# Moving the final RMSNorm and the output stores into the last FFN group's down-projection, with the norm's scale factor kept in PSUM

## The chip, the cores and the metric

The kernel runs on the 8 cores of one Trainium2 chip. Each core works alone on half of one sequence (2048 tokens, with 128 tokens before them as a halo; the second half also runs through 1920 earlier tokens to get the recurrent state). No data passes between cores. The metric is the time on the device, in microseconds, of the slowest core.

## The reference

A two-layer decoder trunk on x of shape (4, 4096, 1024), all in float32:

```python
for i in range(DEPTH):                       # DEPTH = 2
    x = x + mixers[i](rmsnorm(x, mix_norms[i]), *mix_params[i])   # mLSTM, then short gated conv
    x = x + conv_ffn(rmsnorm(x, ffn_norms[i]), *ffn_params[i])
return rmsnorm(x, final_norm)

def rmsnorm(x, g):
    return x * lax.rsqrt(jnp.mean(x * x, axis=-1, keepdims=True) + EPS) * g

def conv_ffn(x, w_up, conv_w, conv_b, w_down):
    u = causal_dwconv(x @ w_up, conv_w, conv_b)      # width 3
    return (jax.nn.silu(u[..., :D_FF]) * u[..., D_FF:]) @ w_down   # D_FF = 2816
```

The part that the change moves is the last line of the trunk, `rmsnorm(x, final_norm)`, and the store of its result.

## The kernel before

The residual stream X stays in SBUF for the whole run as float32, features on partitions: 8 slices of 128 features, 2176 columns of tokens (128 of halo, 2048 of output). The program is a list of instructions for each engine, written in program order; every engine takes its own list strictly in that order. `Prog.add` derives the waits from named keys that an instruction reads or writes. For X the key is a block of 128 columns over all eight slices (`xkeys`, line 193): X0 to X16. An instruction that writes a block waits for all earlier readers of that block, stores too. A helper records each kind of operation, so all matmuls have line 240, all activations line 253, additions and products of two tensors line 256, `scalar_tensor_tensor` line 265 and all DMAs line 268.

The stages follow each other: the mLSTM mixer in chunks of 128 tokens, then three phases with the same frame (`proj_phase`, line 708, and `run_proj`, line 766): FFN of layer 0, short conv mixer, FFN of layer 1, and at the end the final norm (lines 867 to 878) and the stores (`dump_x`, line 698). A fence (line 62) ahead of each of these makes PE, ACT and DVE wait for the last instruction of every other engine.

`norm` (line 305) works on up to 512 columns: eight Squares on ACT into two alternating buffers, eight matmuls with a matrix of ones that sum them over the features into one PSUM bank, Ln and Exp on ACT that turn the sums into rstd, and eight `scalar_tensor_tensor` on DVE that write X times gain times rstd. `proj_phase` first runs it over five column ranges, all on bank 7, into the bf16 copy XN. 

`run_proj` then walks over groups of blocks of 128 hidden features (five groups in an FFN, the last with four blocks) and, in each, over five tiles of columns, `OUT_RANGES` (line 26): 124 to 535, 535 to 946, 946 to 1357, 1357 to 1768, 1768 to 2176. `up(g,k)` computes, for each block, gate and value (16 matmuls into two of banks 0 to 3), the width-3 convolution (two Identity on ACT, four `scalar_tensor_tensor` on DVE), Silu on ACT and the product on DVE. `down(g,k)` multiplies with the down weights, eight output slices in turn over banks 4 to 7, and DVE adds each into X (line 256). The order is up(g,k), then down of the tile before it: in the last group up(4,1), down(4,0), up(4,2), down(4,1), up(4,3), down(4,2), up(4,4), down(4,3), down(4,4). The weights of a group come by DMA from the POOL queue into one of two slots; the last group's are asked for a group ahead.

After the last down the final norm runs over four ranges of 512 columns on banks 0 and 1 in turn, in place in X, each followed by the store of its range from the SP queue.

Of the kernel before, what the change touches and what calls it, by code (L numbers as in the profile page):

```python
# [9 lines left out]
AF = mybir.ActivationFunctionType  # L10
ALU = mybir.AluOpType
# [15 lines left out]
XN0 = 120  # L27
XNW = XW - XN0

V_G = 0  # L30
# [162 lines left out]
def xkeys(c0, c1):  # L193
    return ["X%d" % c for c in range(c0 // 128, (c1 - 1) // 128 + 1)]


def build_program(upto=5):
# [21 lines left out]
    with ExitStack() as st:  # L219
        P = Prog(nc, st)  # L220
# [24 lines left out]
        def ACT(out, in_, func, reads, writes, scale=None, bias=None, accum_out=None):  # L245
            kw = {}
            if scale is not None:
                kw["scale"] = scale
            if bias is not None:
                kw["bias"] = bias  # L250
            if accum_out is not None:
                kw["accum_out"] = accum_out
            P.add("act", lambda e: e.activation(out=out, in_=in_, func=func, **kw), reads, writes)  # L253
# [10 lines left out]
        def STT(out, in0, scalar, in1, op0, op1, reads, writes):  # L264
            P.add("dve", lambda e: e.scalar_tensor_tensor(out=out, in0=in0, scalar=scalar, in1=in1, op0=op0, op1=op1), reads, writes)  # L265

        def DMA(eng, out, in_, reads, writes, sem):
            P.add(eng, lambda e: e.dma_start(out=out, in_=in_), reads, writes, dma_sem=sem)
# [36 lines left out]
        def norm(src_fn, n, gcol, dst_fn, rkeys, wkeys, ssbank, sskey, sqs, lnv, rstd):  # L305
            for kc in range(KC):
                sq = sqs[kc % 2][:, 0:n]
                ACT(sq, src_fn(kc), AF.Square, rkeys, ["sq%d" % (kc % 2)])
                MM(ssbank[:, 0:n], ones_bf[:], sq, kc == 0, kc == KC - 1, ["sq%d" % (kc % 2), "ones_bf"], [sskey])
            ACT(lnv[:, 0:n], ssbank[:, 0:n], AF.Ln, [sskey], ["lnv"], scale=1.0 / D, bias=EPS)  # L310
            ACT(rstd[:, 0:n], lnv[:, 0:n], AF.Exp, ["lnv"], ["rstd"], scale=-0.5)
            for kc in range(KC):
                STT(dst_fn(kc), src_fn(kc), vec[:, gcol + kc:gcol + kc + 1], rstd[:, 0:n], ALU.mult, ALU.mult,
                    list(rkeys) + ["rstd", "vec"], wkeys)

        sqs = [bB.get(512), bB.get(512)]
        lnv = bF.get(512)
# [380 lines left out]
        def dump_x():  # L698
            yv = kview(y)
            for k in range(4):  # L700
                c0 = 128 + 512 * k
                DMA("sp", yv[:, :, 512 * k:512 * k + 512], X[:, :, c0:c0 + 512], xkeys(c0, c0 + 512), [], "yout")
# [5 lines left out]
        def proj_phase(kind, layer, gcol, first_xn):  # L708
            P.set_fence()
            bF.reset()  # L710
            bB.reset()
            sqs2 = [bB.get(512), bB.get(512)]
            lnv2 = bF.get(512)
            rstd2 = bF.get(512)
            if kind == "ffn":
                ag = [bF.get(TW), bF.get(TW)]
                av = [bF.get(TW), bF.get(TW)]
                sg = [bB.get(TW), bB.get(TW)]
                NBMAX = 5
                grp = FFN_GROUPS  # L720
            else:
                tc_ = [bF.get(TW), bF.get(TW)]
                cx = [bF.get(TW), bF.get(TW)]
                yy = [bF.get(TW), bF.get(TW)]
                NBMAX = 4
                grp = SC_GROUPS
            H = [bB.get(NBMAX * TW).rearrange("p (j n) -> p j n", j=NBMAX) for _ in range(2)]
            for k, (a, b) in enumerate(NORM_RANGES):
                wk = ["xn_t%d" % k] + (["xn0", "xn1", "ogT", "hsT"] if first_xn else [])
                norm(lambda kc, a=a, b=b: X[:, kc, a:b], b - a, gcol,  # L730
                     lambda kc, a=a, b=b: XN[:, kc, a - XN0:b - XN0], xkeys(a, b), wk, banks[7], "B7", sqs2, lnv2, rstd2)
            gstate = {}

            def load_w(gidx):
                b0, b1 = grp[gidx]
                nb = b1 - b0
                sl = gstate["slotbase"] + gidx
                s = slot[sl % 2]
                sk = ["slot0", "w_g", "w_k", "w_v", "w_q"] if sl % 2 == 0 else ["slot1a", "slot1b"]
                sem = "slot%d" % (sl % 2)  # L740
                if kind == "ffn":
                    wu = kview(w_up[layer])
                    g_ap = s[:, 0:KC * nb * 128].rearrange("p (k n) -> p k n", k=KC)
                    v_ap = s[:, KC * nb * 128:2 * KC * nb * 128].rearrange("p (k n) -> p k n", k=KC)
                    d_ap = s[:, 2 * KC * nb * 128:2 * KC * nb * 128 + nb * 1024].rearrange("p (j n) -> p j n", j=nb)
                    DMA("pool", g_ap, wu[:, :, b0 * 128:b1 * 128], [], sk, sem)
                    DMA("pool", v_ap, wu[:, :, DFF + b0 * 128:DFF + b1 * 128], [], sk, sem)
                    DMA("pool", d_ap, w_dn[layer][b0 * 128:b1 * 128, :].rearrange("(j p) n -> p j n", p=128), [], sk, sem)
                    return dict(parts=[g_ap, v_ap], down=d_ap, keys=sk, nb=nb, b0=b0)
                else:  # L750
                    wi = kview(w1_in)
                    aps = []
                    for part in range(3):
                        ap = s[:, part * KC * nb * 128:(part + 1) * KC * nb * 128].rearrange("p (k n) -> p k n", k=KC)
                        DMA("pool", ap, wi[:, :, part * D + b0 * 128:part * D + b1 * 128], [], sk, sem)
                        aps.append(ap)
                    d_ap = s[:, 3 * KC * nb * 128:3 * KC * nb * 128 + nb * 1024].rearrange("p (j n) -> p j n", j=nb)
                    DMA("pool", d_ap, w1_out[b0 * 128:b1 * 128, :].rearrange("(j p) n -> p j n", p=128), [], sk, sem)
                    return dict(parts=aps, down=d_ap, keys=sk, nb=nb, b0=b0)

            return dict(kind=kind, layer=layer, grp=grp, H=H, load_w=load_w, gstate=gstate,
                        bufs=(ag, av, sg) if kind == "ffn" else (tc_, cx, yy))

        slot_counter = [0]

        def run_proj(ph, preloaded=None):
            kind, layer, grp, H = ph["kind"], ph["layer"], ph["grp"], ph["H"]
            ph["gstate"]["slotbase"] = slot_counter[0]
            ng = len(grp)
# [60 lines left out]
            def down(gidx, k):  # L830
                P.lbl = "down(%s%d,%d,%d)" % (kind, layer, gidx, k)
                w = W[gidx]
                o0, o1 = OUT_RANGES[k]
                no = o1 - o0
                hb = H[(gidx * 5 + k) % 2]
                hkey = "H%d" % ((gidx * 5 + k) % 2)
                for dc in range(8):
                    bk = dnb[dcnt[0] % len(dnb)]
                    dcnt[0] += 1
                    for j in range(w["nb"]):  # L840
                        MM(banks[bk][:, 0:no], w["down"][:, j, dc * 128:(dc + 1) * 128], hb[:, j, 0:no],
                           j == 0, j == w["nb"] - 1, w["keys"] + [hkey], ["B%d" % bk])
                    TT(X[:, dc, o0:o1], X[:, dc, o0:o1], banks[bk][:, 0:no], ALU.add,
                       ["B%d" % bk] + xkeys(o0, o1), xkeys(o0, o1))

            seq = [(g, k) for g in range(ng) for k in range(5)]
            for idx, (g, k) in enumerate(seq):
                up(g, k)
                if idx > 0:
                    down(*seq[idx - 1])  # L850
                if k == 0 and g + 1 < ng and (g + 1) not in W:
                    W[g + 1] = ph["load_w"](g + 1)
            down(*seq[-1])
            slot_counter[0] += ng

        final_keys = ["yout"] + (["dbgout"] if (DBG and upto == 1) else [])
# [6 lines left out]
            run_proj(ph)  # L863
        if upto >= 4:
            ph = proj_phase("ffn", 1, V_G + 24, False)
            run_proj(ph)
        if upto >= 5:
            P.set_fence()
            bF.reset()
            bB.reset()  # L870
            sqs3 = [bB.get(512), bB.get(512)]
            lnv3 = bF.get(512)
            rstd3 = bF.get(512)
            for k in range(4):
                c0 = 128 + 512 * k
                norm(lambda kc, c0=c0: X[:, kc, c0:c0 + 512], 512, V_G + 32,
                     lambda kc, c0=c0: X[:, kc, c0:c0 + 512], xkeys(c0, c0 + 512), xkeys(c0, c0 + 512),
                     banks[k % 2], "B%d" % (k % 2), sqs3, lnv3, rstd3)
        dump_x()
        P.emit(final_waits=final_keys)  # L880
    nc._knames = P.names
    return nc
# [66 lines left out]
```

How the kernel before makes its waits and increments, by code:

```python
        def run(e, handle):  # L141
            waited = {}
            for ins in lists[e]:
                needs = {}
                for d in ins.deps:
                    if d.is_dma:
                        s, v = d.sem, d.semval
                    else:
                        s, v = engsem[d.eng], d.sigval
                    key = id(s)
                    if key not in needs or needs[key][1] < v:
                        needs[key] = (s, v)
                for key, (s, v) in needs.items():
                    if waited.get(key, 0) < v:
                        handle.wait_ge(s, v)
                        waited[key] = v
                inst = ins.fn(handle)
                try:
                    self.names[str(inst.ins.name)] = ins.lbl
                except Exception:
                    pass
                if ins.is_dma:
                    inst.then_inc(ins.sem, 16)
                elif ins.signals:
                    inst.then_inc(engsem[e], 1)
            if e == "sp":
                for k in final_waits:
                    ent = self.dma_sems[k]
                    handle.wait_ge(ent[0], ent[1])
```

## Time and profile before

| | us |
|---|---|
| median of the two runs | 2245.53 |
| the two runs | 2196.39, 2294.66 |
| the profiled execution | 2204.05 |
| its span on the slowest core (the eight: 2183.0 to 2202.5) | 2202.5 |

The profile is of one execution, taken on its slowest core. The page gives each engine's busy time as a share of the span; the timeline lists instructions in order of time, with the idle time of their engine before them and what ended it in brackets. "PE" is TensorE, "PEld" its weight loads, "DVE" VectorE, "ACT" ScalarE. The names in out<-in are those of the program: X the residual stream, CX the bf16 copy XN (and the mLSTM's buffers), SCF and SCB float32 and bf16 scratch, RA the weights, B a PSUM bank, vecs gains and biases.

### The profile page before, as it was taken

The page shows a single profiled execution, that of the slowest core. Times are in us where ns is not written, and L with a number is a line of the kernel's source. Part 1 is how long each engine was busy: PE and PEld are TensorE (multiplying, and loading weights), DVE is VectorE, ACT ScalarE, POOL GpSimd, SP SyncE. Part 2 cuts the span into 40 slices and gives each one's busy share as a digit, 9 for nine tenths or more (in the row PEclk, how much of TensorE's full clock was granted, in tenths as well). Part 3 has the DMA queues.
Part 4 walks back from the last instruction along what each step waited for, and adds up shares of the span by engine and source line. Part 5 has one row for each costly group of instructions (what it writes and reads, how often), then busy time and mean ns, then how long its engine had stood idle before and what let it go on. Part 6 is the DMA issues. An engine that isn't in the chain of part 4 may idle for free.

```text
span 2202.5 us, 30658 instructions; the slowest of 8 cores (2183.0 to 2202.5 us)
## 1 busy us (share of the span) xinstructions
PE 1793.1 (81%) x9528; PEld 912.6 (41%) x9580; DVE 1410.0 (64%) x2604; ACT 804.7 (37%) x1577; POOL 97.6 (4%) x113
## 2 busy tenths in 40 slices
PE   3477688888866898989888878888789989889884
PEld 1233443434432454544444424444235545444441
DVE  2254444343345888888888765555588888888885
ACT  1123353535454433433334251111344433333334
POOL 1202101010000000000000000000000000000000
PEclk9789888778986999999999969999889999999995
DMA  9811000000017003030305050040300211220004
GB/s 212 179 39 39 1 1 1 1 0 1 1 26 118 1 1 58 1 44 15 58 1 77 1 77 1 1 72 1 56 17 1 32 27 13 46 41 18 1 1 153
DMA packets 54238, 79.04 MB, mean 36 GB/s; under 512 B 1984, under 2 KB 33088, under 8 KB 54080
## 3 DMA queue, kind: packets, MB, share of 16 engines
q0 software_dynamic: 40272, 51.56, 15.6%
q1 hardware_dynamic: 13808, 25.52, 3.7%
q8 instruction: 81, 1.33, 0.2%
q14 instruction: 77, 0.63, 0.1%
HBM read 120.25 MB, written 8.39 MB: 58 GB/s over the span
## 4 chain that ended last, share of the span: by engine, by line
PE 45%; DVE 27%; issue 14%; ACT 8%; DMA 2%; another core or an unknown queue 2%; DVEq 1%; POOL 1%; ACTq 0%; POOLq 0%
PE B L240 44%; DVE SCF L265 16%; ACT SCF L253 5%; DVE CX L265 4%; ACT SCB L253 3%; DVE X L256 2%; DMA RA<-l_w_in 2%; DVE SCB L256 1%; DVEq L155 1%; DVE SCF L256 1%; PE B L243 1%; DVE CX L260 1%; POOL SCB L503 1%; DVE SCF L260 0%
## 5 line engine op out<-in xcount | busy, mean ns | idle before, releaser
L240 PE MATMUL B<-CX,RA 128*128 128x413 bf16 (+3 forms) x5107 | 940.1, 346 | 24.5 <-DVE CX L256 11.2
L240 PEld LDWEIGHTS B<-CX,RA 128*128 128x128 bf16 x5120 | 502.5, 99 | 449.5 <-issue 79.1
L265 DVE SCALAR_TENSOR_TENSOR SCF<-B,vecs,SCF 128x411 f32<-128x411 f32 (+1 forms) x880 | 550.2, 642 | 106.7 <-ACT SCF L253 59.2
L240 PE MATMUL B<-SCB,RA 128*128 128x411 bf16 (+1 forms) x2080 | 440.1, 371 | 138.8 <-DVE X L256 138.2
L253 ACT ACTIVATE SCF<-B,vecs 128x411 f32<-128x411 f32 (+1 forms) x440 | 293.6, 686 | 427.0 <-PE B L240 427.0
L256 DVE TENSOR_TENSOR X<-X,B 128x411 f32<-128x411 f32 (+3 forms) x520 | 303.4, 583 | 145.7 <-PE B L240 110.5
L240 PEld LDWEIGHTS B<-SCB,RA 128*128 128x128 bf16 x2080 | 211.8, 105 | 357.6 <-issue 242.0
L240 PE MATMUL B<-RA,CX 128*128 128x512 bf16 (+1 forms) x1122 | 259.3, 372 | 31.8 <-DVE CX L265 15.6
L253 ACT ACTIVATE SCB<-SCF 128x411 bf16<-128x411 f32 (+3 forms) x284 | 157.2, 564 | 305.8 <-DVE SCF L265 292.0
L265 DVE SCALAR_TENSOR_TENSOR CX<-X,vecs,SCF 128x411 bf16<-128x411 f32 (+5 forms) x192 | 128.5, 669 | 114.4 <-ACT SCF L253 99.0
L240 PE MATMUL B<-SCB,ones_bf 128*128 128x512 bf16 (+5 forms) x223 | 100.9, 474 | 111.6 <-ACT SCB L253 81.8
L253 ACT ACTIVATE SCF<-SCF 128x4 f32<-128x4 f32 (+6 forms) x238 | 88.0, 370 | 213.8 <-DVE SCF L256 122.0
L240 PEld LDWEIGHTS B<-RA,CX 128*128 128x128 bf16 x1160 | 99.9, 106 | 139.1 <-issue 84.6
L256 DVE TENSOR_TENSOR SCB<-SCB,SCF 128x411 bf16<-128x411 bf16 (+1 forms) x220 | 129.5, 589 | 24.6 <-ACT SCB L253 1.6
L253 ACT ACTIVATE SCF<-B 128x512 f32<-128x512 f32 (+7 forms) x125 | 59.8, 479 | 183.8 <-PE B L240 161.4
L253 ACT ACTIVATE SCB<-X 128x411 bf16<-128x411 f32 (+3 forms) x160 | 82.0, 559 | 78.8 <-DVE X L256 47.3
L253 ACT ACTIVATE SCB<-B 128x512 bf16<-128x512 f32 (+2 forms) x149 | 78.8, 546 | 76.3 <-PE B L240 47.0
L240 PEld LDWEIGHTS B<-SCB,ones_bf 128*128 128x128 bf16 x224 | 23.0, 103 | 193.7 <-issue 192.3
L256 DVE TENSOR_TENSOR SCF<-SCF,B 128x4 f32<-128x4 f32 (+2 forms) x136 | 38.4, 282 | 92.6 <-PE B L240 84.4
L260 DVE TENSOR_SCALAR CX<-SCF,vecs 128x512 bf16<-128x512 f32 (+1 forms) x40 | 17.9, 446 | 103.8 <-ACT SCF L253 103.8
L265 DVE SCALAR_TENSOR_TENSOR SCF<-SCF,vecs 128x411 f32<-128x411 f32 (+1 forms) x80 | 51.7, 646 | 41.6 <-ACT SCF L253 37.0
L503 POOL TENSOR_TENSOR SCB<-X 128x512 bf16<-128x512 f32 (+2 forms) x64 | 58.8, 947 | 381.3 <-PE B L240 322.1
(40 smaller groups left out, 545.6 us busy)
## 6 DMA issues: line engine op xcount, KB each, us to landing
RA<-l_w_up POOLq DMA_DIRECT2D x12, 1024.0 KB, 14.3
RA<-l_w_up POOLq DMA_DIRECT2D x8, 1280.0 KB, 17.1
RA<-l_w_in POOLq DMA_DIRECT2D x8, 1024.0 KB, 20.0
X<-xm SPq DMA_DIRECT2D x4, 2048.0 KB, 28.1
y<-X SPq DMA_DIRECT2D x4, 2048.0 KB, 6.9
X<-xp SPq DMA_DIRECT2D x3, 2048.0 KB, 27.1
RA<-l_w_down POOLq DMA_DIRECT2D x6, 1024.0 KB, 21.4
RA<-l_w_down POOLq DMA_DIRECT2D x4, 1280.0 KB, 26.4
```

The source lines that it names most:

```text
L155: handle.wait_ge(s, v)
L240: P.add("pe", lambda e: e.matmul(out, lhsT=lhsT, rhs=rhs, start=start, stop=stop), reads, writes)
L243: P.add("pe", lambda e: e.transpose(out, in_, ident), list(reads) + ["cb"], writes)
L253: P.add("act", lambda e: e.activation(out=out, in_=in_, func=func, **kw), reads, writes)
L256: P.add("dve", lambda e: e.tensor_tensor(out=out, in0=in0, in1=in1, op=op), reads, writes)
L260: P.add("dve", lambda e: e.tensor_scalar(out=out, in0=in0, scalar1=s1, scalar2=None, op0=op0), reads, writes)
L265: P.add("dve", lambda e: e.scalar_tensor_tensor(out=out, in0=in0, scalar=scalar, in1=in1, op0=op0, op1=op1), reads, writes)
L503: P.add("pool", lambda e: e.tensor_tensor(out=sq, in0=xin, in1=xin, op=ALU.mult), rk, ["sq%d" % (kc % 2)])
```

## The change

Three edits. In `norm`, Exp writes rstd back into the PSUM bank that holds the sums, and the DVE scalings read it there; the rstd buffer in SBUF is no longer used by it. In `proj_phase` the five norms alternate between banks 6 and 7. The final norm leaves its place behind the fence: `run_proj` gets a function that is called after each down of the last group, and in the last FFN it runs the norm over that tile's columns in place in X, on bank 7 (which is also one of the banks of down), and issues the store of the tile on the SP queue. The five tiles are those of `OUT_RANGES`, the first cut to begin at column 128, instead of four ranges of 512. The fence ahead of the final norm and `dump_x` are gone. The order in the last group becomes up(4,1), down(4,0), final(0), up(4,2), down(4,1), final(1), up(4,3), down(4,2), final(2), up(4,4), down(4,3), final(3), down(4,4), final(4).

```diff
@@ norm
-            ACT(rstd[:, 0:n], lnv[:, 0:n], AF.Exp, ["lnv"], ["rstd"], scale=-0.5)
+            ACT(ssbank[:, 0:n], lnv[:, 0:n], AF.Exp, ["lnv"], [sskey], scale=-0.5)
             for kc in range(KC):
-                STT(dst_fn(kc), src_fn(kc), vec[:, gcol + kc:gcol + kc + 1], rstd[:, 0:n], ALU.mult, ALU.mult,
-                    list(rkeys) + ["rstd", "vec"], wkeys)
+                STT(dst_fn(kc), src_fn(kc), vec[:, gcol + kc:gcol + kc + 1], ssbank[:, 0:n], ALU.mult, ALU.mult,
+                    list(rkeys) + [sskey, "vec"], wkeys)
@@ proj_phase
-                     lambda kc, a=a, b=b: XN[:, kc, a - XN0:b - XN0], xkeys(a, b), wk, banks[7], "B7", sqs2, lnv2, rstd2)
+                     lambda kc, a=a, b=b: XN[:, kc, a - XN0:b - XN0], xkeys(a, b), wk, banks[6 + k % 2], "B%d" % (6 + k % 2),
+                     sqs2, lnv2, rstd2)
@@ run_proj
+            def down2(g, k):
+                down(g, k)
+                if after_last_down is not None and g == ng - 1:
+                    after_last_down(k)
+
             for idx, (g, k) in enumerate(seq):
                 up(g, k)
                 if idx > 0:
-                    down(*seq[idx - 1])
+                    down2(*seq[idx - 1])
...
-            down(*seq[-1])
+            down2(*seq[-1])
@@ build_program
-        if upto >= 5:
-            P.set_fence()
...
-            for k in range(4):
-                c0 = 128 + 512 * k
-                norm(lambda kc, c0=c0: X[:, kc, c0:c0 + 512], 512, V_G + 32,
-                     lambda kc, c0=c0: X[:, kc, c0:c0 + 512], xkeys(c0, c0 + 512), xkeys(c0, c0 + 512),
-                     banks[k % 2], "B%d" % (k % 2), sqs3, lnv3, rstd3)
-        dump_x()
+                def final_tile(k):
+                    P.lbl = "final(%d)" % k
+                    o0, o1 = OUT_RANGES[k]
+                    o0 = max(o0, 128)
+                    n = o1 - o0
+                    norm(lambda kc: X[:, kc, o0:o1], n, V_G + 32, lambda kc: X[:, kc, o0:o1],
+                         xkeys(o0, o1), xkeys(o0, o1), banks[7], "B7", sq_, ln_, rs_)
+                    DMA("sp", yv[:, :, o0 - 128:o1 - 128], X[:, :, o0:o1], xkeys(o0, o1), [], "yout")
+                run_proj(ph, after_last_down=final_tile)
```

## Rows read from the trace of the kernel before

**Rows 1.** The page's first line and its part 1: busy time and share.

```profile
span 2202.5 us, 30658 instructions; the slowest of 8 cores (2183.0 to 2202.5 us)
...
PE 1793.1 (81%) x9528; PEld 912.6 (41%) x9580; DVE 1410.0 (64%) x2604; ACT 804.7 (37%) x1577; POOL 97.6 (4%) x113
```

**Rows 2.** Timeline of DVE, last FFN group: start, length, instruction, idle before.

```profile
2083.22 5.39 DVE L256 TENSOR_TENSOR X<-X,B 128x411 f32<-128x411 f32 x8
2089.19 2.79 DVE L265 SCALAR_TENSOR_TENSOR SCF<-B,vecs,SCF 128x411 f32<-128x411 f32 x4 [0.57 <-ACT SCF L253]
2092.09 0.59 DVE L256 TENSOR_TENSOR SCB<-SCB,SCF 128x411 bf16<-128x411 bf16 x1
...
2102.49 4.01 DVE L256 TENSOR_TENSOR X<-X,B 128x411 f32<-128x411 f32 x6
...
2110.14 2.80 DVE L265 SCALAR_TENSOR_TENSOR SCF<-B,vecs,SCF 128x411 f32<-128x411 f32 x4 [1.54 <-ACT SCF L253]
...
2131.08 2.77 DVE L265 SCALAR_TENSOR_TENSOR SCF<-B,vecs,SCF 128x408 f32<-128x408 f32 x4 [1.52 <-ACT SCF L253]
...
2144.31 3.32 DVE L256 TENSOR_TENSOR X<-X,B 128x411 f32<-128x411 f32 x5
...
2152.94 3.31 DVE L256 TENSOR_TENSOR X<-X,B 128x408 f32<-128x408 f32 x5 [0.46 <-DVE X L256]
```

**Rows 3.** Timeline of PE in the same group.

```profile
2083.95 2.95 PE L240 MATMUL B<-SCB,RA 128*128 128x411 bf16 x16 [2.29 <-DVE X L256]
2086.73 11.36 PE L240 MATMUL B<-CX,RA 128*128 128x413 bf16 x64
```

**Rows 4.** Stretches at the first FFN's start: busy us, PEclk, DMA share, GB/s.

```profile
690.00:715.00 25.00, 14.62 (x32) 3.34 (x32) 19.75 (x31) 18.37 (x38) 0.00 (x0) 0.50 0.86 134
715.00:722.00 7.00, 7.00 (x32) 3.54 (x32) 5.46 (x9) 2.44 (x4) 0.00 (x0) 0.77 0.01 2
```

**Rows 5.** Timeline of the tail: final norm and stores.

```profile
2156.45 1.15 ACT L253 ACTIVATE SCB<-X 128x512 bf16<-128x512 f32 x2 [13.41 <-DVE X L256]
...
2165.46 6.74 DVE L265 SCALAR_TENSOR_TENSOR X<-X,vecs,SCF 128x512 f32<-128x512 f32 x8 [9.21 <-ACT SCF L253]
...
2188.50 6.74 DVE L265 SCALAR_TENSOR_TENSOR X<-X,vecs,SCF 128x512 f32<-128x512 f32 x8 [0.87 <-ACT SCF L253]
...
2195.31 0.37 SPq L268 DMA_DIRECT2D y<-X  x1
```

**Rows 6.** Timeline at the starts of the short conv stage and the last FFN.

```profile
1271.56 1.28 ACT L253 ACT_TABLE_LOAD   x1 [0.73 <-PE B L240]
1274.18 5.95 DVE L265 SCALAR_TENSOR_TENSOR CX<-X,vecs,SCF 128x415 bf16<-128x415 f32 x8 [8.38 <-ACT SCF L253]
...
1581.18 5.96 DVE L265 SCALAR_TENSOR_TENSOR CX<-X,vecs,SCF 128x415 bf16<-128x415 f32 x8 [6.77 <-ACT SCF L253]
```

**Rows 7.** Timeline at the start of the first FFN.

```profile
702.77 0.55 ACT L253 ACTIVATE SCF<-SCF 128x411 f32<-128x411 f32 x1 [0.15 <-DVE CX L265]
...
715.20 7.28 PE L240 MATMUL B<-CX,RA 128*128 128x413 bf16 x32
...
722.71 2.69 DVE L265 SCALAR_TENSOR_TENSOR SCF<-B,vecs,SCF 128x411 f32<-128x411 f32 x4
724.17 1.28 ACT L253 ACT_TABLE_LOAD   x1 [3.71 <-DVE SCF L265]
...
724.35 2.96 PE L240 MATMUL B<-CX,RA 128*128 128x413 bf16 x16 [1.88 <-DVE SCF L265]
...
726.19 0.59 DVE L256 TENSOR_TENSOR SCB<-SCB,SCF 128x411 bf16<-128x411 bf16 x1 [0.79 <-ACT SCB L253]
```

**Rows 8.** DMA issues: operation, count, KB each, median us from issue to landing.

```profile
y<-X SPq DMA_DIRECT2D x4, 2048.0 KB, 6.9
```

**Rows 9.** DVE groups by form: count, busy us, mean ns, idle before.

```profile
L265 DVE SCALAR_TENSOR_TENSOR SCF<-B,vecs,SCF 128x411 f32<-128x411 f32 x704 | 440.5, 642 | 85.1 <-ACT SCF L253 46.7 <-DVE SCF L265 1.8
...
L265 DVE SCALAR_TENSOR_TENSOR SCF<-SCF,vecs 128x411 f32<-128x411 f32 x64 | 41.4, 646 | 33.3 <-ACT SCF L253 29.7 <-DVE SCF L265 0.5
```

More of the change, by code:

```diff
@@ L759, in load_w, with run_proj @@
                     return dict(parts=aps, down=d_ap, keys=sk, nb=nb, b0=b0)
-            return dict(kind=kind, layer=layer, grp=grp, H=H, load_w=load_w, gstate=gstate,
+            return dict(kind=kind, layer=layer, grp=grp, H=H, load_w=load_w, gstate=gstate, nscr=(sqs2, lnv2, rstd2),
                         bufs=(ag, av, sg) if kind == "ffn" else (tc_, cx, yy))
         slot_counter = [0]
-        def run_proj(ph, preloaded=None):
+        def run_proj(ph, after_last_down=None):
             kind, layer, grp, H = ph["kind"], ph["layer"], ph["grp"], ph["H"]
@@ L865, in build_program @@
             ph = proj_phase("ffn", 1, V_G + 24, False)
-            run_proj(ph)
-        if upto >= 5:
-            P.set_fence()
[L869 to L873, printed above, removed]
-            for k in range(4):
-                c0 = 128 + 512 * k
-                norm(lambda kc, c0=c0: X[:, kc, c0:c0 + 512], 512, V_G + 32,
-                     lambda kc, c0=c0: X[:, kc, c0:c0 + 512], xkeys(c0, c0 + 512), xkeys(c0, c0 + 512),
-                     banks[k % 2], "B%d" % (k % 2), sqs3, lnv3, rstd3)
-        dump_x()
+            if upto >= 5:
+                sq_, ln_, rs_ = ph["nscr"]
+                yv = kview(y)
+                def final_tile(k):
[7 more added lines that the diff above has]
+                run_proj(ph, after_last_down=final_tile)
+            else:
+                run_proj(ph)
+        if upto < 5:
+            dump_x()
         P.emit(final_waits=final_keys)
```

## The prediction

> **What bounds the kernel now.** I read the page's parts first, then the timelines of DVE, PE and ACT around the last stage, then the same three engines at the starts of the other stages, because those starts hold the same RMSNorm that the change moves. TensorE is busy 1793.1 us and DVE 1410.0 us of the 2202.5 us span [rows 1], but these are averages. In the FFN stage a tile of four blocks is set by DVE: from one group of eight X additions to the next it is 19.3 us at first and 61.1 us for three tiles (2083.22 to 2144.31) [rows 2]; in the first of them the four convolution blocks are 13.3 us (2089.19 to 2102.49), the eight additions 5.4 to 6.1 us, and 0.57 us (1.54 and 1.52 in the next two) is DVE waiting for the first block of the next tile. PE needs 11.36 us for the 64 up matmuls and 2.95 us for each half of a down tile and stands idle 2.29 us in the middle of it, because the second half waits for DVE to empty banks [rows 3]. So whatever enters DVE's list or makes DVE wait in this stage is paid in full; PE has about 2 us to spare per tile.
>
> After the last addition (2152.94 + 3.31 = 2156.25) the tail begins: squares on ACT from 2156.45, the first of the four 512-column scalings on DVE 9.21 us after the last addition, the last one from 2188.50 to 2195.24, the last store issued at 2195.31, and the end at 2202.5 [rows 1, 5]. The tail is 46.25 us, 7.26 of it behind the last scaling.
>
> **What the change does to it, part by part.** I add along DVE, from the additions of down(4,0) on. The span before is 2202.5 us and the execution's own time 2204.05, so 1.55 us lie around it.
>
> *Norms inside the last group, k = 0, 1, 2.* In the lists, final(k) stands between down(4,k) and up(4,k+2). The squares name all X blocks of the tile, so they begin after its last addition; DVE's next instruction after that addition is the scaling, which needs rstd; the convolution of up(4,k+2) is queued behind the scaling on DVE, its Identity behind Ln and Exp on ACT, its matmuls behind the eight reductions on PE. Nothing covers DVE while the norm's chain runs. The chain's length from last addition to first scaling stands in the rows: 8.38 us with 415 columns where Silu's table has to be exchanged for Ln's, 6.77 us where it need not [rows 6], 9.21 us with 512 columns and the exchange [rows 5]. Between 415 and 512 that is 0.0086 us a column, so 411 columns take 8.35 us. The eight scalings took 5.96 us with 415 columns [rows 6] and 6.74 with 512 [rows 5]; I take 5.9. Going back to Silu costs the next tile a table load: in the first FFN the load took 1.28 us and DVE idled 0.79 us for the first gated product [rows 7]; I take 0.7, since 0.1 passes there in any block (2092.09 [rows 2]). That makes 14.95 us a tile. Of the idle times before, 0.57 + 1.54 + 1.52 = 3.63 us disappear, because PE and ACT prepare block 0 while DVE scales. Three tiles: 3 x 14.95 - 3.63 = **+41.2 us**.
>
> The clock: in the reductions of a norm PE is thinly used and the granted clock was 0.50 from 690 to 715, that is 1.2 GHz; the 32 up matmuls after it took 7.28 us [rows 4, 7], where 32 take 5.7 us at full clock (half of 11.36) [rows 3]. The clock in that stretch was 0.77, so it had come back inside it. ACT had its sums 2.6 us before the scaling (load at 1271.56, scaling at 1274.18 [rows 6]), so PE is free at 8.35 - 2.6 = 5.7 us; 5.7 + 7.28 = 13.0 us, while block 2 can only start when DVE has emptied the first bank, 1.64 us into the convolution (722.71 to the next matmuls at 724.35 [rows 7]), at 8.35 + 5.9 + 1.64 = 15.9 us. So I cost the low clock at nothing; the cover is those 2.9 us. Without it (all 64 matmuls at half speed, about 22 us) PE ends at 27.7, some 3.6 us too late for the last block, whose convolution would have ended at 14.25 + 14.0, and the second half of down at half speed adds 1.5: 5.1 us a tile, 15 us for three.
>
> *Norm 3 and the shared block.* final(3) stands between down(4,3) and down(4,4), with no convolution between: 8.35 + 5.9 = 14.25 us. It also issues the store of tile 3, which reads block X13 (columns 1664 to 1791); the additions of down(4,4) write X13, so DVE waits until that store has landed. Stores 0 to 2 share blocks with the next tile too, but there 13.3 us of convolution lie between and cover the 6.9 us of a store [rows 8]. Store 3 holds 1644 KB against 2048: 5.6 us if all of it goes with the bytes, 7.0 if none; I take 6.7 with issue and wait. After that wait both addition groups go at the slow pace of 6.1 us (2102.49 to 2110.14 - 1.54 [rows 2]), 12.2 against 11.94 us now. Sum 14.25 + 6.7 + 0.3 = **+21.2 us**.
>
> *Tail.* What is left after the last addition is one norm of 408 columns, with Ln's table still in place: 6.7 us, scalings 5.9, store 6.7 (5.8 to 7.3 by the same argument): 19.3 against 46.25 us, **-26.95 us**. The fence and the 4 x 512 cut go with the old tail and cost nothing of their own.
>
> *rstd in PSUM, two banks.* The first edit keeps rstd in the bank of the sums, the second alternates banks 6 and 7 at the stage starts. It frees Exp of the wait for the scalings of the norm before: 0.15 us in the row shown [rows 7], four norms a stage, three stages: **-1.8 us**. Each bank is needed again two norms later, after its scalings have ended. Whether a scaling is dearer with rstd in PSUM, no row shows; the same instruction on 411 columns took 646 ns with all operands in SBUF and 642 ns with one in PSUM [rows 9], so I take no difference; the bound from these rows is 4 ns either way, under 0.2 us on the 40 scalings of the final norm. Exp into PSUM is not in the trace either; into SBUF it took 0.55 us [rows 7], and I take the same, with half of that either way as bounds: five times on the path, 1.4 us. The Trainium skill (VectorE: DVE Perf Modes, section The TRN2 errata) gives a VectorE operation with its source in PSUM 62 cycles more than one in SBUF; by that the final norm's scalings would cost an estimated 2.6 us more and the time would be 2240. The rows above show no such step, so the sum goes by them.
>
> Sum: 41.2 + 21.2 - 26.95 - 1.8 = +33.7 us; 2204.05 + 33.7 = **2238 us**, 1.5% slower. The median shown, 2245.53, is of two runs at 2196.39 and 2294.66; the profiled execution lies by the lower.
>
> **Rivals.**
> *PE stays at the low clock through the up tiles.* +15 us on top: 2253. For it: each tile then starts behind eight thin microseconds. Against: in the first FFN the clock came back within 32 matmuls [rows 4, 7]. It decides if the up matmuls of a tile end more than some 18 us after its reductions.
> *The table exchange is dearer inside the tiles.* Four exchanges to Ln and three to Silu stand where one stood. If each cost twice what the rows show on the path, 1.61 us (8.38 - 6.77 [rows 6]) and 0.7 us more, that is 4 x 1.61 + 3 x 0.7 = 8.5 us: 2246. For it: it is paid seven times in a stage where nothing hides it. Against: the rows already show the whole exchange on a path with nothing beside it, 1.61 us with a load of 1.28 [rows 6, 7]. It decides if the chain in a tile is over 9.5 us. ScalarE: Activation LUTs, section What ACT_TABLE_LOAD costs, in the Trainium skill says so in its way: a drain of about 1.38 us behind each load; six more of them are an estimated 8.3 us. The 1.61 us measured here leave no room for it.
> *The chains hide, and the time is not slower.* If squares, reductions and Ln/Exp ran while DVE still worked on a neighbouring tile, only 5.9 + 0.7 - 1.2 us a tile would remain for k = 0 to 2 (16.2), 5.9 + 0.3 for k = 3, and the tail gives 26.95 and the banks 1.8: -6.3 us, 2198. For it: ACT and PE have time. Against: the lists put nothing on DVE between the additions and the scaling. It decides once more than 8 of the 8.35 us are covered in each tile.
> That the time falls by over 2% (44 us) has no mechanism: the tail can give at most 46.25 - 19.3 = 27 us.
>
> **How the numbers follow.** Forecast 0.75, low clock 0.12, dear exchange 0.07, hidden 0.06. The forecast's own range: chain 0.4 us either way four times, stores -2.2 to +1.1, Exp 1.4, clock up to one tile's 5.1: 2232 to 2247. The whole range reaches down halfway to the hidden case, 2216, and up past the low clock to 2280, because a median of unequal runs like the one shown can stand 41 us above the profiled time. Two per cent of 2204, about what a measurement of this kernel can tell from no change, is 2248: slower takes three quarters of the low clock, a third of the dear exchange and 0.06 of the forecast, 0.17; faster 0.02; same 0.81.
>
> **What would show it.** In the profile after: DVE idle of about 8.3 us before each scaling of X, put down to ACT's Exp; four scaling groups inside the last group's stretch; table loads at every tile; DVE idle of about 6.7 us before the last additions that ends with a store; one norm and one store after the last addition, 19 us. At the stage starts Exp no longer waits for DVE and the scalings keep their 0.65 us. I would be wrong if the squares start before a tile's last addition, if DVE does other work during the chain, if the clock is 0.5 through a whole up tile, or if the last store group doesn't hold up down(4,4).

## The result and the profile after

The changed kernel is slower. Its time is 1.019 times that of before (95% interval 1.0159 to 1.0221). This ratio, like all ratios below, leaves out executions of either kernel in which a whole die of four cores ran at a lower clock. The median of all its runs was 2250.93 us against 2205.95. The profiled execution took 2239.61 us against 2204.05, 35.6 us more; the forecast was 2238 and +33.7. So the profiled time is close to the forecast and the direction was forecast (1.5% slower), but most of the chance stood on "within 2%", as if that could not be told from no change, and the comparison's interval is 0.3% wide on either side. Which part of the 1.9% is the change's is taken up under the experiments.

The page's first line and its part 1:

```profile
span 2238.1 us, 30773 instructions; the slowest of 8 cores (2219.3 to 2238.1 us)
...
PE 1819.4 (81%) x9588; PEld 919.9 (41%) x9588; DVE 1409.2 (63%) x2612; ACT 814.5 (36%) x1593; POOL 96.6 (4%) x113
```

DVE works as long as before (1409.2 us against 1410.0 [rows 1]) in a span that is 35.6 us longer: all of it is waiting. Where, the timeline of DVE shows, from the additions of down(4,0) to the last scaling (start, length, instruction, idle before and who ended it):

```profile
2084.42 3.33 DVE L256 TENSOR_TENSOR X<-X,B 128x411 f32<-128x411 f32 x5
...
2098.13 5.83 DVE L265 SCALAR_TENSOR_TENSOR X<-X,vecs,B 128x407 f32<-128x407 f32 x8 [7.71 <-ACT B L253]
2103.88 2.69 DVE L265 SCALAR_TENSOR_TENSOR SCF<-B,vecs,SCF 128x411 f32<-128x411 f32 x4
2107.36 0.59 DVE L256 TENSOR_TENSOR SCB<-SCB,SCF 128x411 bf16<-128x411 bf16 x1 [0.79 <-ACT SCB L253]
...
2117.77 4.01 DVE L256 TENSOR_TENSOR X<-X,B 128x411 f32<-128x411 f32 x6
...
2132.03 5.87 DVE L265 SCALAR_TENSOR_TENSOR X<-X,vecs,B 128x411 f32<-128x411 f32 x8 [8.14 <-ACT B L253]
...
2151.70 4.02 DVE L256 TENSOR_TENSOR X<-X,B 128x411 f32<-128x411 f32 x6
...
2166.25 5.87 DVE L265 SCALAR_TENSOR_TENSOR X<-X,vecs,B 128x411 f32<-128x411 f32 x8 [8.44 <-ACT B L253]
...
2185.88 4.01 DVE L256 TENSOR_TENSOR X<-X,B 128x411 f32<-128x411 f32 x6
...
2200.13 5.86 DVE L265 SCALAR_TENSOR_TENSOR X<-X,vecs,B 128x411 f32<-128x411 f32 x8 [8.14 <-ACT B L253]
2212.45 3.31 DVE L256 TENSOR_TENSOR X<-X,B 128x408 f32<-128x408 f32 x5 [6.46 <-DMA y<-X]
...
2226.06 5.83 DVE L265 SCALAR_TENSOR_TENSOR X<-X,vecs,B 128x408 f32<-128x408 f32 x8 [6.81 <-ACT B L253]
```

A tile now takes 33.9 us from additions to additions (2117.77 to 2151.70), where it took 20.4 on average (61.1 for three) [rows 2]. Each of the five norms makes DVE wait for Exp, in the bank now, and the last additions wait 6.46 us for a store. From 2084.42 to the end at 2238.1 it is 153.7 us; before, from 2083.22 to 2202.5, 119.3 [rows 1, 2]. These 34.4 us are all but 1.2 of the difference. (The two profiles are of two cores, 0 and 1; all eight are compared under the experiments.)

### The profile page after: what moved, and what is told of

It is laid out like the page before. It is cut to its first block, busy times and chain, and to the rows that moved or that the text cites. A ratio compares the mean times of both kernels' runs of the same rounds, so it can differ in the third digit from the quotient of the medians.

```text
span 2238.1 us, 30773 instructions; the slowest of 8 cores (2219.3 to 2238.1 us)
## 1 busy us (share of the span) xinstructions
PE 1819.4 (81%) x9588; PEld 919.9 (41%) x9588; DVE 1409.2 (63%) x2612; ACT 814.5 (36%) x1593; POOL 96.6 (4%) x113
## 3 DMA queue, kind: packets, MB, share of 16 engines
q8 instruction: 81, 1.33, 0.3%
## 4 chain that ended last, share of the span: by engine, by line
PE 47%; DVE 25%; issue 13%; ACT 9%; DMA 2%; another core or an unknown queue 1%; DVEq 1%; POOL 1%; ACTq 0%; POOLq 0%; SPq 0%
PE B L240 46%; DVE SCF L265 16%; ACT SCF L253 5%; ACT SCB L253 4%; DVE X L256 2%; DMA RA<-l_w_in 2%; DVE CX L265 1%; DVE SCB L256 1%; DVE SCF L256 1%; DVEq L155 1%; DVE X L265 1%; PE B L243 1%; POOL SCB L503 1%; DVE CX L260 1%
## 5 line engine op out<-in xcount | busy, mean ns | idle before, releaser
L240 PE MATMUL B<-CX,RA 128*128 128x413 bf16 (+3 forms) x5120 | 951.7, 348 | 31.5 <-DVE SCF L265 17.4
L240 PE MATMUL B<-SCB,RA 128*128 128x411 bf16 (+1 forms) x2080 | 450.8, 377 | 149.8 <-DVE X L256 143.7
L240 PE MATMUL B<-RA,CX 128*128 128x512 bf16 (+1 forms) x1160 | 267.4, 376 | 29.3 <-DVE CX L265 14.4
L240 PE MATMUL B<-SCB,ones_bf 128*128 128x411 bf16 (+6 forms) x232 | 99.5, 452 | 109.5 <-ACT SCB L253 80.9
L253 ACT ACTIVATE SCF<-SCF 128x4 f32<-128x4 f32 (+3 forms) x218 | 76.8, 352 | 209.5 <-DVE SCF L256 120.8
L253 ACT ACTIVATE SCB<-X 128x411 bf16<-128x411 f32 (+4 forms) x168 | 83.9, 543 | 115.6 <-DVE X L256 83.0
L265 DVE SCALAR_TENSOR_TENSOR CX<-X,vecs,B 128x411 bf16<-128x411 f32 (+3 forms) x128 | 83.2, 650 | 66.1 <-ACT B L253 54.1
```

The source lines that it names most:

```text
L240: P.add("pe", lambda e: e.matmul(out, lhsT=lhsT, rhs=rhs, start=start, stop=stop), reads, writes)
```

## The experiments

**Is the rest of the 1.9% the change's?** The kernel before and the changed one, both unedited, were timed again together, with each of the two halves of the change alone beside them.

> The kernel before, unchanged, timed as if it were a change: its time should be that of before (ratio 1.000). The page after shows the last FFN group and tail 34.4 us longer, but the times stand 42 us apart. If the extra 8 us are scatter of the granted clock in the mLSTM stage (250 to 690 us, granted clock 0.82 to 0.89 over the cores), the eight cores' spans here scatter as widely as those of the changed kernel (about 20 us within one run). If the change brings the lower clock, the spread here is clearly smaller.

> The changed kernel, unchanged, timed again beside before on one chip. My theory (34 us in the last stage and nothing elsewhere): ratio 1.016. Rival (the change also costs about 8 us elsewhere, through the clock): 1.019 to 1.020 again.

Measured: the kernel before against itself 0.9989 (0.9967 to 1.0012), the changed kernel 1.0155 (1.0129 to 1.0181). The second comparison gives 34 us, the size of the last stage. What lifts single runs goes with neighbouring cores at a lower granted clock, as in this profiled execution of the fusion alone (the third experiment here). Its cores 4 and 5 are 16 and 10 us behind the median of the other die. The rows give core 4 and that median, then, for core 0 and for core 4, the stretch from 250 to 690 us, which is the mLSTM stage (the third number from the end is the granted clock), and the first scalings of the first FFN:

```profile
core 4: 2236.8 us, clock 0.889
...
die 0 (median of its cores): 2220.4 us, clock 0.900
...
250.00:690.00 440.00, 343.29 (x2029) 171.54 (x2027) 191.63 (x477) 207.23 (x521) 27.42 (x28) 0.87 0.12 18
250.00:690.00 440.00, 352.06 (x1976) 176.88 (x2009) 181.49 (x461) 197.57 (x501) 27.42 (x28) 0.83 0.08 12
...
672.99 5.96 DVE L265 SCALAR_TENSOR_TENSOR CX<-X,vecs,SCF 128x415 bf16<-128x415 f32 x8 [6.86 <-ACT SCF L253]
686.58 5.96 DVE L265 SCALAR_TENSOR_TENSOR CX<-X,vecs,SCF 128x415 bf16<-128x415 f32 x8 [6.86 <-ACT SCF L253]
```

Core 4 ends 15.9 us behind core 0 and is 13.6 us behind already when the first FFN begins; in the mLSTM stage its granted clock was 0.83 against 0.87. So most of the lag is there before the last stage, in which the change lies. In the first comparison's profiles this clock was 0.82 to 0.83 on four cores of the changed kernel and 0.83 on three of the kernel before. The time is that of the slowest core, so such a pair sets it. In the first comparison a core's mean clock stood under 0.893 in 8 of 9 runs of the changed kernel; the one run without took 2231.62 us, the others 2239.61 to 2252.51. In the second comparison it was 2 of 6 runs of the changed kernel, 6 of 18 of the kernel before, 7 of 11 of the first half of the change alone and 4 of 6 of the second half alone. So the pair comes to all of these kernels; the runs without it are 2225.88 to 2231.86 us for the changed kernel against 2190.36 to 2199.33. With and without it, the median over all cores of these 6 and 18 runs is 2223.4 us against 2187.8: **35.6 us, 1.6%**. Why the pair came more often to the changed kernel in the first comparison is not explained.

The last stage can be read on each core by itself, whatever its clock before: from the last additions ahead of the last group, those of down(3,4), to the end of the core's span. On the slowest core of the kernel before (span 2202.5) and of the changed one (2238.1) these additions are

```profile
2062.30 3.31 DVE L256 TENSOR_TENSOR X<-X,B 128x408 f32<-128x408 f32 x5
...
2063.49 3.31 DVE L256 TENSOR_TENSOR X<-X,B 128x408 f32<-128x408 f32 x5
```

The table gives this stretch, read in the same way on the eight cores of the profiled executions:

| | median of the eight cores, us | lowest to highest |
|---|---|---|
| kernel before | 140.2 | 140.1 to 141.2 |
| kernel before, second profile | 140.2 | 140.1 to 140.2 |
| changed kernel | 174.6 | 174.4 to 175.1 |
| changed kernel, second profile | 175.2 | 174.2 to 177.9 |
| move alone, rstd in SBUF | 174.8 | 174.5 to 175.6 |
| no chain for tiles 0 to 3 | 142.2 | 141.7 to 142.7 |
| store of tile 3 issued late | 169.0 | 168.2 to 173.6 |
| keys of its own | 160.5 | 160.3 to 160.8 |
| chain spread, scalings on DVE | 126.0 | 123.9 to 127.3 |
| chain spread, three tiles on GpSimd | 130.5 | 128.6 to 133.0 |
| chain spread, tile 0 on GpSimd | 124.4 | 123.9 to 126.9 |

The last stage of the changed kernel is 34.4 us longer by these medians, on cores at either clock.

> Only the first two edits: rstd in PSUM, norms alternating over banks 6 and 7; the final norm stays at the end. My prediction had -1.8 us for the whole run (ratio 0.999). The trace after shows no gain at the stage starts (scaling to scaling 6.75 us against 6.71): then 0 us, ratio 1.000. Rival: these edits carry the unexplained 8 us: ratio 1.004.

```diff
+            ACT(ssbank[:, 0:n], lnv[:, 0:n], AF.Exp, ["lnv"], [sskey], scale=-0.5)
...
+                     ..., xkeys(a, b), wk, banks[6 + k % 2], "B%d" % (6 + k % 2), sqs2, lnv2, rstd2)
```

Measured: 1.0018 (0.9998 to 1.0037). No gain. The timelines show where it is missing: of the changed kernel, and then of the kernel before, DVE and ACT in the norms at the first FFN's start.

```profile
694.64 5.87 DVE L265 SCALAR_TENSOR_TENSOR CX<-X,vecs,B 128x411 bf16<-128x411 f32 x8 [0.79 <-ACT B L253]
701.39 5.89 DVE L265 SCALAR_TENSOR_TENSOR CX<-X,vecs,B 128x411 bf16<-128x411 f32 x8 [0.88 <-ACT B L253]
...
700.70 0.52 ACT L253 ACTIVATE B<-SCF 128x411 f32<-128x411 f32 x1
701.15 0.97 ACT L253 ACTIVATE SCB<-X 128x411 bf16<-128x411 f32 x2
702.54 0.98 ACT L253 ACTIVATE SCB<-X 128x411 bf16<-128x411 f32 x2 [0.41 <-PE B L240]
```

```profile
696.77 5.90 DVE L265 SCALAR_TENSOR_TENSOR CX<-X,vecs,SCF 128x411 bf16<-128x411 f32 x8 [0.82 <-ACT SCF L253]
...
703.22 0.97 ACT L253 ACTIVATE SCB<-X 128x411 bf16<-128x411 f32 x2
704.49 0.98 ACT L253 ACTIVATE SCB<-X 128x411 bf16<-128x411 f32 x2 [0.31 <-PE B L240]
```

Exp has lost its wait of 0.15 us [rows 7], but the third square now waits 0.41 us for PE instead of 0.31: the first sum of a norm starts 0.1 us later behind its square. From scaling to scaling it is 6.75 us against 6.71 (696.77 to 703.48), and from the first norm's scalings to the fifth's 26.93 us against 26.92. The bank's wait for DVE is the only new thing there; that it costs the 0.1 us even where DVE has long finished was not tried by itself.

> Only the move of the final norm and stores into the last group; rstd stays in SBUF and the stage norms on bank 7. My theory: all of the change's time is here, +34 us, ratio 1.016, and the profile shows the same waits of DVE before each scaling of X (7.7 to 8.4 us) and before the last additions (6.5 us). Rival (part of it comes from rstd in PSUM): 1.012 or less.

```diff
+            ACT(rstd[:, 0:n], lnv[:, 0:n], AF.Exp, ["lnv"], ["rstd"], scale=-0.5)
...
+                     ..., xkeys(a, b), wk, banks[7], "B7", sqs2, lnv2, rstd2)
```

Measured: 1.0173 (1.0144 to 1.0203), with a pair of cores at the lower clock in four of six runs; the two runs without took 2226.43 and 2226.97 us, as the whole change does without it. DVE waited 8.1 to 8.2 us before each of the first four scalings and 6.56 us for the store, and the last stage is as long as in the changed kernel (174.8 us). The change's time is in the move; where rstd lies makes no difference that these runs show.

**What the chain costs.**

> The changed kernel without squares, sums, Ln and Exp for tiles 0 to 3; their scalings multiply by a buffer of ones (this part of the result is left out), tile 4 keeps its norm. Order, scalings, stores and waits stay. My theory (DVE waits 7.7 to 8.4 us for each chain and 0.7 us for the way back to Silu's table, less the idle times of about 0.5 to 1.5 us that come back): the four tiles lose 4 x 8.1 + 3 x 0.7 - 3 x 1.2 = 31 us, tile 4 pays a table load of 1.6 again: about 29 us shorter than the changed kernel, ratio to before 1.002. Rival (the scalings' own 5.9 us and the store's wait set the price): under 12 us shorter.

```diff
+                    if k < 4:
+                        for kc in range(KC):
+                            STT(X[:, kc, o0:o1], X[:, kc, o0:o1], vec[:, V_G + 32 + kc:V_G + 33 + kc], rs_[:, 0:n],
+                                ALU.mult, ALU.mult, xkeys(o0, o1) + ["rs_one", "vec"], xkeys(o0, o1))
+                    else:
+                        norm(...)
```

Measured: 1.0022 (1.0012 to 1.0032), 29 us less than the changed kernel's 1.0155, as expected; the last stage is 32.4 us shorter (142.2 us against 174.6). Its timeline of DVE:

```profile
2079.58 5.87 DVE L265 SCALAR_TENSOR_TENSOR X<-X,vecs,SCF 128x407 f32<-128x407 f32 x8
...
2088.16 0.59 DVE L256 TENSOR_TENSOR SCB<-SCB,SCF 128x411 bf16<-128x411 bf16 x1
...
2169.54 3.31 DVE L256 TENSOR_TENSOR X<-X,B 128x408 f32<-128x408 f32 x5 [8.75 <-DMA y<-X]
```

The scaling follows the additions at once and the product no longer waits for Silu's table. What is left over the kernel before is 5 us by the times and 2 us in the last stage: 23.5 us of scalings and the wait for the store (8.75 us here), against a tail shorter by 26.5 us (2175.35 to 2195.1 is 19.75) and the 3.6 us of idle time that the scalings fill. So the price of the change is the unhidden chain, not the scalings as such.

**What the shared block costs.**

> The changed kernel, but the store of tile 3 is issued behind the additions of down(4,4) instead of ahead of them, so those additions no longer wait for it to land. My theory (the shared block X13 makes DVE wait 6.5 us, and the store then hides behind the norm of tile 4): the idle time before the last additions goes from 6.5 us to nothing and the whole is 6 to 7 us shorter than the changed kernel, ratio to before about 1.012. Rival (the store's time comes back behind the scaling of tile 4, which now waits for it): no change, ratio 1.0155.

```diff
+                    if k == 4:
+                        DMA("sp", yv[:, :, 1229:1640], X[:, :, 1357:1768], xkeys(1357, 1768), [], "yout")
                     norm(lambda kc: X[:, kc, o0:o1], n, V_G + 32, ...)
-                    DMA("sp", yv[:, :, o0 - 128:o1 - 128], ...)
+                    if k != 3:
+                        DMA("sp", yv[:, :, o0 - 128:o1 - 128], ...)
```

Measured: 1.0145 (1.0129 to 1.0161), which can't be told from 1.0155. The timeline shows where the rest went:

```profile
2189.86 5.87 DVE L265 SCALAR_TENSOR_TENSOR X<-X,vecs,B 128x411 f32<-128x411 f32 x8 [8.14 <-ACT B L253]
2195.83 2.63 DVE L256 TENSOR_TENSOR X<-X,B 128x408 f32<-128x408 f32 x4
...
2210.88 5.83 DVE L265 SCALAR_TENSOR_TENSOR X<-X,vecs,B 128x408 f32<-128x408 f32 x8 [8.06 <-DMA y<-X]
```

The wait before the additions is gone, but the scaling of tile 4 writes the shared block too and now waits for the store, 8.06 us instead of 6.81 for its own chain. From the scaling of tile 3 to the end it is 33.0 us (2189.86 to a span of 2222.9) against 38.0: 4.9 us less in the profile of the 6.5 expected, and over the eight cores the last stage is 5.5 us shorter (169.0 us against 174.6). The rival was right in kind, but its size is 1.3 us: the theory came nearer than the times alone would show.

> The changed kernel, in the same order, but in the last group each tile has a key of its own and each scaled slice too, instead of the shared blocks of 128 columns. Two things go with it: the additions of down(4,4) no longer wait for store 3 (6.5 us), and the eight scalings of a tile no longer wait for each other (the run with hidden chains shows 4.5 us instead of 5.9). My theory: 6.5 + 5 x 1.35 = 13 us less than the changed kernel, ratio 1.0095, with DVE still idle about 8 us before each scaling. Rival (store 3 comes back elsewhere, as when it was issued late): 8 to 9 us less, ratio 1.0115.

```diff
-                       ["B%d" % bk] + xkeys(o0, o1), xkeys(o0, o1))
+                       ["B%d" % bk] + xk, xk)              # in the last group xk = ["XT%d" % k]
...
-                    list(rkeys) + [sskey, "vec"], wkeys)
+                    list(rkeys) + [sskey, "vec"], wkeys if own is None else [own % kc])
...
+                         ["XT%d" % k], [], banks[7], "B7", sq_, ln_, rs_, own="XU%d_%%d" % k)
```

Measured: 1.0084 (1.0058 to 1.0111), some 15 us less than the changed kernel; the last stage is 14.1 us shorter (160.5 us against 174.6), where the theory had 13 and the rival 8 to 9. DVE's timeline:

```profile
2084.07 4.48 DVE L265 SCALAR_TENSOR_TENSOR X<-X,vecs,B 128x407 f32<-128x407 f32 x8 [7.60 <-ACT B L253]
...
2181.28 4.51 DVE L265 SCALAR_TENSOR_TENSOR X<-X,vecs,B 128x411 f32<-128x411 f32 x8 [8.31 <-ACT B L253]
2185.71 2.62 DVE L256 TENSOR_TENSOR X<-X,B 128x408 f32<-128x408 f32 x4
```

The store is waited for nowhere, eight scalings take 4.5 us, and the chain is still waited for in full.

**A version without the waits.**

> Kernel before with the final norm moved as the change does, but the chain is spread over the work of the tile after next: the squares of tile k lie on ACT between the Identities and the Silu of the blocks of up(4,k+2), the sums behind later blocks on PE in a bank of their own (down keeps three), Ln and Exp behind the last Silu, scaling on DVE behind down(4,k+1); tiles have keys of their own instead of shared blocks, the store of the last tile is cut in two. My theory (only the chain and the shared block make the change slow): from the additions of down(4,0) on about 104 us instead of 119, so 15 us shorter than before, ratio 0.993. Rival (DVE is the bound whatever the order, and its 23.6 us of scalings eat what the tail gives): 1.000 or above.

The squares of tile k lie between the Identities and the Silu of the blocks of up(4,k+2), its sums behind later blocks, Ln and Exp behind the last Silu, and one Silu on a single column brings that table back early:

```diff
+                        if fk is not None:
+                            for kc in ((0, 1, 2), (3, 4, 5), (6, 7), ())[j]:
+                                f_sq(fk, kc)
                         ACT(sg[par][:, 0:no], ag[par][:, 0:no], AF.Silu, ...)
...
                 up(g, k, fk)                     # fk = k - 2 in the last group
+                if fk is not None:
+                    f_rstd(fk, True)             # Ln, Exp, one-column Silu
                 if idx > 0:
                     down(*seq[idx - 1])
+                if fk is not None:
+                    f_scale(fk, lambda kc: "dve")
+                    f_store(fk)
```

Measured: 0.9932 (0.9914 to 0.995), 2176.2 to 2176.9 us in three runs; **faster than both**, than the kernel before by 0.7%. DVE's timeline, and ACT's at the end of a tile:

```profile
2094.12 5.39 DVE L256 TENSOR_TENSOR X<-X,B 128x411 f32<-128x411 f32 x8
2099.42 4.51 DVE L799 SCALAR_TENSOR_TENSOR X<-X,vecs,SCF 128x407 f32<-128x407 f32 x8
2103.85 2.69 DVE L265 SCALAR_TENSOR_TENSOR SCF<-B,vecs,SCF 128x411 f32<-128x411 f32 x4
...
2165.34 4.53 DVE L799 SCALAR_TENSOR_TENSOR X<-X,vecs,SCF 128x408 f32<-128x408 f32 x8 [1.19 <-ACT SCF L253]
...
2092.87 1.28 ACT L253 ACT_TABLE_LOAD   x1
...
2095.32 1.28 ACT L253 ACT_TABLE_LOAD   x1
```

Additions, scaling and convolution follow each other without a gap. The first table load of a tile lies beside the end of the last block on DVE, the second beside the additions, and DVE waits for neither; the last norm waits 1.19 us for its chain instead of 6.81, since the scaling of tile 3 runs beside it. The last stage is 14.1 us shorter than before (126.0 us against 140.2; the forecast had 15), but not by the forecast's terms alone. It had the scalings at 5.9 us a tile; with slice keys they take 4.5, some 7 us for five tiles, and additions that wait for PE (up to 1.34 us a time) take part of that back. Against the changed kernel's last stage the version is 48.5 us shorter; keys of its own alone gave 14.1 of them, so the order, with the last store cut in two, gives some 34.

> As e5, but tiles 0 to 2 are scaled on GpSimd, with two instructions each (times rstd, times gain); tiles 3 and 4 on DVE. Theory (DVE's list is the bound in this stage, GpSimd has nothing else to do there): 3 x 5.9 = 18 us less than e5, ratio about 0.985. Rival (GpSimd, about 0.9 us an instruction, is slow or disturbs DVE, so that the last stores come late): no better than e5.

```diff
-                    f_scale(fk, lambda kc: "dve")
+                    f_scale(fk, lambda kc: "pool")       # X * rstd, then X * gain, on GpSimd
```

Measured: 0.9955 (0.9935 to 0.9975), 0.2% behind the version with all scalings on DVE; the last stage is 4.5 us longer (130.5 us against 126.0). GpSimd's timeline, first pair and last:

```profile
2092.15 1.04 POOL L800 TENSOR_TENSOR X<-X,SCF 128x407 f32<-128x407 f32 x1 [138.78 <-DVE X L256]
2093.44 1.32 POOL L803 TENSOR_SCALAR X<-X,vecs 128x407 f32<-128x407 f32 x1 [0.25 <-POOL X L800]
...
2153.68 1.46 POOL L803 TENSOR_SCALAR X<-X,vecs 128x411 f32<-128x411 f32 x1 [0.17 <-POOL X L800]
```

A tile takes GpSimd some 20 us, so it ends at 2155.1, and the SP queue issues its last four stores from 2155.22 on. The four were in flight together: the two halves of tile 4's store took 19.7 and 20.5 us to land, against 5.1 with all scalings on DVE, though DVE is done at 2161. The rival was right, by the stores. Nor did DVE gain the 18 us: from the additions of down(3,4) to the end of the last scaling it took 112.8 to 112.9 us on all eight cores against 118.4 to 118.6 with all scalings on DVE, 5.6 us less. Additions of down(4,4) also waited 5.42 us for PE, which had gone into the sums of tile 3.

> As e5, but only tile 0 is scaled on GpSimd, which took 20 us for a tile when it had tiles 0 to 2; it is through long before the last tiles. Theory (DVE's list sets the stage; three tiles on GpSimd were no gain only because its last stores fell together with those of tiles 3 and 4): 4.5 us less than e5, ratio 0.991. Rival (GpSimd beside DVE slows the stage): no better than e5, 0.993 or above.

```diff
+                    f_scale(fk, lambda kc: "pool" if fk == 0 else "dve")
```

Measured: 0.9932 (0.99 to 0.9965), the same as with all scalings on DVE, on a chip where pairs of cores at a lower clock were frequent; its two shortest runs are 2173.74 and 2176.0 us. The last stage tells them apart: 124.4 us against 126.0. On DVE, from the additions of down(3,4) to the end of the last scaling, it is 115.2 to 115.8 us on the eight cores against 118.4 to 118.6, 2.7 us less and not 4.5. With the scaling gone from DVE's list, waits that it had covered are there again, behind the additions of down(4,1):

```profile
2104.09 5.39 DVE L256 TENSOR_TENSOR X<-X,B 128x411 f32<-128x411 f32 x8
2110.76 2.80 DVE L265 SCALAR_TENSOR_TENSOR SCF<-B,vecs,SCF 128x411 f32<-128x411 f32 x4 [1.28 <-ACT SCF L253]
2113.98 0.59 DVE L256 TENSOR_TENSOR SCB<-SCB,SCF 128x411 bf16<-128x411 bf16 x1 [0.42 <-ACT SCB L253]
```

They are 1.7 us of the 4.5. The stores took 10.8 to 13.5 us to land here, against 5.1 to 9.4, so that of the 2.7 us some 1.6 are left at the end.

## Why the prediction was right in its size and wrong in what it made of it

The four terms of the sum, against the profile of the changed kernel:

| term | forecast, us | measured, us |
|---|---|---|
| norms inside the last group, three tiles | +41.2 | +40.4 (2084.42 to 2185.88, against 61.1) |
| norm 3 and the shared block | +21.2 | +21.4 (2185.88 to 2219.25, against 11.94) |
| tail | -26.95 | -27.4 (2219.25 to 2238.1, against 46.25) |
| rstd in PSUM, two banks | -1.8 | none |

The first three are each right within 1 us and for the reason given, so the nearness of the time is not luck.

- **Chain on DVE's path**: forecast 8.35 us for 411 columns; waited 8.14, 8.44 and 8.14, and 7.71 for the 407 columns of tile 0 (8.11 in the second profile). Right, and shown by leaving it out: 29 us of the 34 by the times, 32 by the last stage.
- **Scalings** 5.9 us: 5.83 to 5.87. **Silu's table**: 0.79 us waited in each following tile, as at the stage starts [rows 7]; the exchange is no dearer inside a tile. The Trainium skill (ScalarE: Activation LUTs, What ACT_TABLE_LOAD costs) has a drain of about 1.38 us behind each load; the trace disagrees. The chain with the load took 8.14 us and the one without 6.81, a difference of 1.33 with a load of 1.28.
- **The low clock**: the 32 up matmuls behind a norm took 7.38 us, then PE waited 2.81 us for DVE. The cover of 2.9 us held:

```profile
2095.32 7.38 PE L240 MATMUL B<-CX,RA 128*128 128x413 bf16 x32
2105.52 7.38 PE L240 MATMUL B<-CX,RA 128*128 128x413 bf16 x32 [2.81 <-DVE SCF L265]
...
2099.00:2101.00 2.00, 2.00 (x14) 1.10 (x12) 1.78 (x3) 0.78 (x2) 0.00 (x0) 1.00 0.00 0
2105.50:2107.50 2.00, 1.98 (x6) 0.88 (x7) 1.11 (x3) 1.99 (x3) 0.00 (x0) 0.50 1.03 389
```

  The granted clock was low twice in the 64 up matmuls of a tile, not once: it was back at 1.00 (2.4 GHz) by 2099 and, after PE's wait of 2.81 us, at 0.50 (1.2 GHz) again. DVE had no gap in those blocks either way.
- **The shared block**: forecast 6.7 us, waited 6.46 (7.15 and 6.56 in the second profile and in the move alone). The additions after it took 6.8 us (2212.45 to 2219.25) instead of 6.1. **Tail**: 19.3 forecast, 6.81 + 5.83 + 6.1 = 18.8 measured (store issued at 2231.97, end at 2238.1).
- **rstd in PSUM, two banks**: forecast -1.8 us, measured none (1.0018 by itself, and 26.93 us against 26.92 over the norms of a stage). This is the term of the sum that failed. I took away a wait on ACT and did not ask what the new key adds: the first sum on PE starts 0.1 us later, from what cause is argued above and not shown. The scalings are no dearer with rstd in PSUM: 643 ns on 411 columns, where the same scalings in the kernel before took 647 (the first of the rows below). The Trainium skill (VectorE: DVE Perf Modes, The TRN2 errata) charges 62 cycles more for a PSUM source; the trace disagrees.

```profile
L265 DVE SCALAR_TENSOR_TENSOR CX<-X,vecs,SCF 128x411 bf16<-128x411 f32 x72 | 46.6, 647 | 13.9 <-ACT SCF L253 7.0 <-DVE CX L265 0.5
...
L265 DVE SCALAR_TENSOR_TENSOR CX<-X,vecs,B 128x411 bf16<-128x411 f32 x72 | 46.3, 643 | 13.9 <-ACT B L253 7.0 <-DVE CX L265 0.5
L265 DVE SCALAR_TENSOR_TENSOR X<-X,vecs,B 128x411 f32<-128x411 f32 x24 | 15.4, 643 | 26.9 <-ACT B L253 24.7
```

- **The step that failed** is the last, from +33.7 us to the chances. I gave 0.81 to "within 2%" because 2% (44 us) was taken as about what a measurement can tell from no change, while the terms were known to a few microseconds each and none pointed to zero. In its place the runs showed intervals of 0.1 to 0.3% on either side, 2 to 7 us, and the loss is 1.55% (1.0129 to 1.0181), far outside them. A forecast of +33.7 us with a range of 2232 to 2247 of its own, both ends slower than 2204, should have been read as slower. The further 8 us of the first comparison are not a term of the sum: they go with pairs of cores at a lower granted clock, whose lag is there before the last stage begins and which the second comparison had in equal share for both kernels.

## What to carry to other kernels

Moving a step into a loop hides it only if every engine in its chain has other work queued between the chain's links. Here each list held the chain back to back, so DVE, the engine that sets the stage, waited for ACT and PE in every tile; two tiles later, spread over the blocks and with keys of its own, the same norm made the kernel 0.7% faster instead of 1.6% slower. And work taken off the engine that sets the stage gives back less than its length, where it had covered waits of the same engine (2.7 us of 4.5). And the keys that order the work belong to the edit: a block shared by two tiles made additions wait for a store to memory (6.46 us), and a key shared by the slices of a tile made each scaling wait for the one before.

## What the runs showed of the hardware

- Scalings on DVE that wait for each other through a semaphore start 0.75 us apart (eight in 5.87 us); with slice keys of their own they start 0.55 us apart (eight in 4.5 us), though each one is still 0.64 us long: their ends overlap.
- GpSimd took 0.91 to 1.07 us to multiply 128x411 float32 by a tensor and 1.32 to 1.49 us by one value per partition, where DVE did both in one instruction of 0.64 us.
- Two table loads per tile, each 1.28 us, lay beside DVE's last block and additions in the version without the waits, and DVE waited for neither.
- Store times varied: with no other store of the core in flight 1.6 MB landed in 5.8 to 7.2 us in the changed kernel (5.8 to 11.3 in the one without chains), and 0.6 MB took 19.7 us behind three others.
